# A two-layer hybrid model with routed experts on one core: the second mixer with turned output and memory heads in pairs, and weight loads issued behind the expert rows

## The chip, the cores and the metric

The kernel runs on one core of a Trainium2 chip. The metric is the time of one execution on the device in microseconds (us), as the median of several runs. The core has five engines with instruction queues of their own: TensorE (PE, with its weight loads as PEld), VectorE (DVE), ScalarE (ACT), GpSimd (POOL) and SyncE (SP), which issues most transfers. They meet only at semaphores.

## The reference

The input has 512 tokens of width 1024; there are two layers. Each layer is a mixer, an output projection with residual, and a mixture of 32 experts (two per token). The mixer of layer 0 is an attention with latent keys; that of layer 1, which the change is about, subtracts each value from the mean of the last 2, 4, 8 or 16 tokens, by group of 192 features, and multiplies each group by a matrix of its own. In both layers 256 of the 1024 columns attend to a memory of 256 rows with 4 heads. Cut to what matters:

```python
def multiscale_pool(u, w_group, scale):          # u: 512 x 768, 4 groups of 192
    for g, win in enumerate((2, 4, 8, 16)):
        outs.append((cg - shifted) / count - ug[:, :, g])    # window mean minus value
    d = jnp.stack(outs, axis=2)
    y = jnp.einsum('bsgc,gcd->bsgd', d, w_group).reshape(B, S, C)
    return y * scale

def memory_cross_attention(qc, mem_k, mem_v):    # 4 heads of 64
    s = jnp.einsum('bshd,bmhd->bhsm', q, mem_k) * (64 ** -0.5)
    p = jax.nn.softmax(s, axis=-1)
    return jnp.einsum('bhsm,bmhd->bshd', p, mem_v)

z = rmsnorm(x, g_mix[1]) @ w_in_pool[0]                     # layer 1
mix = multiscale_pool(z[..., :768], w_pool_mix[0], pool_scale[0])
xa = memory_cross_attention(z[..., 768:], mem_k, mem_v)
x = x + jnp.concatenate([mix, xa], axis=-1) @ w_o[1]
x = x + hierarchical_moe(rmsnorm(x, g_ffn[1]), ...)
return rmsnorm(x, g_final)
```

## The kernel before

The whole model is one program; each engine has its instructions written out by hand in order, and the order of the work is that order plus the semaphore waits. Activations stay in SBUF as four tiles of 128 tokens. PSUM has eight banks of 128 x 512 values, addressed as `bank(0)` to `bank(7)`. Large regions of SBUF are reused: `WE` has two slots of expert weights, `WIN` and `XN` are the third slot, `HT` and `T` are work space. What the text calls a turn is a transpose by TensorE (a product with `ident`). A product that needs the contracted dimension on the partitions needs its tokens turned first.

Two weight products per layer, the in-projection of layer 1 and both output projections, are made of three products each: weights and activations are split by ScalarE into a rounded part (`weights_hi`, `tokens_hi`) and by a subtraction into the rest (`w_pool_lo`, `w_out_lo`, `tokens_lo`).

**End of layer 0.** The experts run in 16 pairs through the three slots. A pair's rows are scattered by GpSimd to DRAM (`expert_rows`, L528). When the last scatter has landed, GpSimd raises `moe_done`, and SP reads the rows back (L399) for VectorE to add them to `X` with their weights (L1159). The same SP queue issues, ahead of that, the input weights of layer 1 (L364), the group matrices `w_mix` (L367), `pool_scale` broadcast to all partitions (L369) and the output weights of layer 1 (L395). ScalarE splits the input weights (L681), VectorE forms their rests (L989), six of eight before it adds the expert rows.

**Start of layer 1.** The normed tokens are turned in eight blocks of 128 features (L1426) into banks 0 and 1 alternately; ScalarE and VectorE empty each bank (L672, L980). The in-projection (L1448) follows, in banks 2 to 5. Its output is kept by token: `U` (768 columns) and `QC` (256, scaled).

**The second mixer.** TensorE turns `QC` (L1875), then makes the eight window products (L1885 to L1890: values times a band matrix, giving the windowed differences `dT` turned, in banks 6 and 7). ScalarE and VectorE copy them out and between these copies split the output weights, L681 and L989. Then come the scores of head 0 (L1460), the group products (L1906: `dT` as the stationary operand, output by token, 128 x 192 each), VectorE's multiplication by the broadcast scale (L1400), and the four heads one after the other (`cross_attention`): scores, exponentials (L653), turns (L1477), copies, product with the values (L1489, output by token, 128 x 64 each), division by the sum (L969). At the end all mixed tokens are turned (L1503) and split, and the output projection (L1515) runs.

Layer 0's memory heads are written otherwise: the scores of two heads at once (`mem_scores`, L1701), probabilities scaled before they are turned (L1254, L1710), and a product that gives turned output (`mem_product`, L1719), so that nothing has to be turned again. GpSimd forms the rests of layer 0's output weights (L490).

SP loads the experts of pair 0 of layer 1 once the group products are read out, and those of pair 1 once the output projection is through, since their slots are used by the mixer until then.

## Time and profile before

| what | value |
|---|---|
| median of 3 runs | 1034.63 us (1034.36 to 1036.26) |
| the profiled execution | 1035.32 us, span of the core 1033.6 us |
| granted TensorE clock, mean | 0.911 of full speed |
| PE busy | 806.6 us (78%) |
| PEld busy | 530.0 us (51%) |
| DVE busy | 308.9 us (30%) |
| ACT busy | 243.4 us (24%) |
| POOL busy | 104.8 us (10%) |
| bytes moved | 259.19 MB |

The span is the time from the first to the last instruction of the core; the execution's own time lies some microseconds around it. The busy times are sums over each engine's instructions; they overlap. The granted clock is the mean share of full speed at which TensorE was allowed to run.

### The profile page before, as it was taken

Reading aid. Unit: us, or ns where it says so; the run is one execution under the profiler, and the core shown is the slowest. Engines: PE = TensorE matmul, PEld = TensorE weight load, DVE = VectorE, ACT = ScalarE, POOL = GpSimd, SP = SyncE. Lnnn points to the kernel's source line nnn. Section 1 sums busy time; section 2 is a strip of 40 time slices with the busy share of each in tenths; the row PEclk is TensorE's granted clock in tenths of the full one; section 3 lists DMA queues with packets and bytes.
Section 4 is the critical chain, followed back from the end, with each engine's and each line's share of the span. In section 5 each row is a group of like instructions: output and inputs, shape, how many; then the busy total and the mean of one; then the engine's idle time right before and its main releaser. Section 6 shows DMA issues by size and latency. Waiting matters only on the chain. (4 is left out here: it accounts for less than half of the span.)

```text
span 1033.6 us, 11726 instructions
## 1 busy us (share of the span) xinstructions
PE 806.6 (78%) x4748; PEld 530.0 (51%) x4748; DVE 308.9 (30%) x627; ACT 243.4 (24%) x534; POOL 104.8 (10%) x149
## 2 busy tenths in 40 slices
PE   5998899897399987777704989899649998777860
PEld 3685455684355544444403878778335554444520
DVE  4156777422411110110137117232331111101006
ACT  5155666212011110110124015221201111101112
POOL 4010111100101110100020000000011111010000
PEclk9999999999599999999955989579859999999995
DMA  9500000427879999999981002400879999999936
GB/s 340 222 1 1 1 1 1 168 98 285 333 287 420 419 421 419 420 419 422 396 312 47 1 1 81 184 21 1 331 289 363 418 420 419 420 420 421 419 147 244
DMA packets 50184, 259.19 MB, mean 251 GB/s; under 512 B 13744, under 2 KB 14800, under 8 KB 24912
## 3 DMA queue, kind: packets, MB, share of 16 engines
q1 hardware_dynamic: 40688, 241.56, 57.5%
q0 software_dynamic: 9440, 16.84, 4.6%
q8 instruction: 40, 0.66, 0.3%
q14 instruction: 16, 0.13, 0.0%
HBM read 251.94 MB, written 23.20 MB: 266 GB/s over the span
## 5 line engine op out<-in xcount | busy, mean ns | idle before, releaser
L1563 PE MATMUL bank<-WE,T 128*64 128x256 f32 x1408 | 163.0, 388 | 28.1 <-DMA WE<-in_w_expert_gate_dram 13.3
L1563 PEld LDWEIGHTS bank<-WE,T 128*64 128x64 f32 x1408 | 106.3, 140 | 91.5 <-issue 33.2
L1121 DVE TENSOR_TENSOR T<-bank,T 128x256 f32<-128x256 f32 x32 | 13.6, 425 | 272.0 <-ACT T L819 272.0
L1576 PE MATMUL bank<-WE,T 128*64 128x512 f32 x352 | 80.4, 598 | 16.6 <-ACT T L826 15.0
L1563 PE MATMUL bank<-WIN,T 128*64 128x256 f32 x640 | 74.1, 387 | 18.1 <-DMA WIN<-in_w_expert_gate_dram 10.6
L528 POOL DMA_INDIRECT expert_rows<-T,SIDX x32 | 32.1, 1004 | 411.3 <-DVE T L1128 411.3
L819 ACT ACTIVATE T<-bank 128x256 f32<-128x256 f32 x32 | 12.3, 384 | 261.0 <-PE bank L1563 261.0
L1563 PEld LDWEIGHTS bank<-WIN,T 128*64 128x64 f32 x640 | 48.5, 139 | 47.2 <-issue 18.0
L1426 PE MATMUL bank<-ident,XN 128*128 128x128 f32 x112 | 25.3, 369 | 57.6 <-DVE XN L924 50.6
L519 POOL DMA_INDIRECT HT<-xn_rows,GIDX x32 | 32.7, 1021 | 320.1 <-DVE GIDX L1108 304.6
L1128 DVE COPY T<-bank 128x512 f32<-128x512 f32 x32 | 22.1, 692 | 134.7 <-PE bank L1576 134.7
L1576 PEld LDWEIGHTS bank<-WE,T 128*64 128x64 f32 x352 | 25.4, 136 | 56.4 <-issue 37.6
L1426 PEld LDWEIGHTS bank<-ident,XN 128*128 128x128 f32 x112 | 18.0, 203 | 69.8 <-DVE XN L924 44.8
L1557 PE MATMUL bank<-ident,HT 128*128 128x128 f32 x256 | 38.5, 295 | 16.1 <-DMA HT<-xn_rows,GIDX 16.1
L833 ACT ACTIVATE T<-bank 128x512 f32<-128x512 f32 x32 | 19.1, 597 | 130.9 <-PE bank L1576 130.9
L1557 PEld LDWEIGHTS bank<-ident,HT 128*128 128x128 f32 x256 | 31.9, 193 | 28.0 <-DMA HT<-xn_rows,GIDX 16.4
L1576 PE MATMUL bank<-XN,T 128*64 128x512 f32 x160 | 36.5, 598 | 9.5 <-issue 6.7
L1448 PE MATMUL bank<-WIN,HT 128*128 128x416 f32 (+1 forms) x128 | 36.3, 446 | 0.0
L1760 PE MATMUL bank<-T,WE 96*128 96x512 f32 (+3 forms) x96 | 32.0, 454 | 0.0
L621 ACT ACTIVATE XN<-X 128x1024 f32<-128x1024 f32 x16 | 16.8, 1048 | 64.1 <-DVE X L998 37.9
L1448 PEld LDWEIGHTS bank<-WIN,HT 128*128 128x128 f32 x128 | 24.2, 190 | 11.8 <-issue 10.2
L812 ACT ACTIVATE T<-bank 128x512 f32<-128x512 f32 x32 | 19.1, 597 | 42.5 <-PE bank L1557 42.5
(287 smaller groups left out, 1267.6 us busy)
## 6 DMA issues: line engine op xcount, KB each, us to landing
WE<-in_w_expert_gate_dram SPq DMA_DIRECT2D x44, 1024.0 KB, 23.0
WE<-in_w_expert_up_dram SPq DMA_DIRECT2D x44, 1024.0 KB, 24.2
WE<-in_w_expert_down_dram SPq DMA_DIRECT2D x44, 1024.0 KB, 24.8
WIN<-in_w_expert_gate_dram SPq DMA_DIRECT2D x20, 1024.0 KB, 25.4
WIN<-in_w_expert_up_dram SPq DMA_DIRECT2D x20, 1024.0 KB, 25.3
XN<-in_w_expert_down_dram SPq DMA_DIRECT2D x20, 1024.0 KB, 23.9
WE<-in_w_o_dram SPq DMA_DIRECT2D x2, 4096.0 KB, 30.5
WE<-in_w_in_pool_dram SPq DMA_DIRECT2D x1, 4096.0 KB, 39.0
```

The lines of the kernel that those rows point to most:

```text
L519: pool.indirect_dma_start(out=XG[:, b, :], out_offset=None, in_=xn_dram[l], in_offset=bass.IndirectOffsetOnAxis(ap=GIDX[:, i:i + 1], axis= ...
L528: pool.indirect_dma_start(out=y_dram[l], out_offset=bass.IndirectOffsetOnAxis(ap=SIDX[:, i:i + 1], axis=0), in_=YS[:, b, :], in_offset=Non ...
L621: act.activation(rows_of(n)[:, t, :], src[:, t, :], ACT.Square, accum_out=stat[:, t:t + 1])\
L812: act.activation(XGT[:, i % 2, 0:4, :], bank(0, 4, P), ACT.Copy).then_inc(sem("xgt_act"), 1)
L833: act.activation(YS[:, i % 2, 0:D // 2], bank(6), ACT.Copy).then_inc(sem("ys_act"), 1)
L1128: dve.tensor_copy(YS[:, i % 2, D // 2:], bank(7)).then_inc(sem("ys_dve"), 1)
L1426: ins = pe.transpose(bank(k % 2)[:, t * P:(t + 1) * P], rows_of(n)[:, t, k:D:KD], ident[:, :])
L1448: ins = pe.matmul(bank(banks_of(t, j))[:, 0:b - a], tokens[:, k, t * P:(t + 1) * P], w[:, k, a:b], start=(k == 0 and m == 0), stop=(k == K ...
L1557: yield pe.transpose(bank(k // 4)[:, (k % 4) * P:(k % 4 + 1) * P], XG[:, b, k:D:KD], ident[:, :])
L1563: ins = pe.matmul(out_[half(e), :], XGT[:, b, k, half(e)], units[e][:, k * FE:(k + 1) * FE], start=(k == 0), stop=(k == KD - 1))
L1576: ins = pe.matmul(bank(6 + j)[half(e), :], AT[:, k, half(e)], units[e][:, k * D + j * 512:k * D + (j + 1) * 512], start=(k == 0), stop=(k ...
L1760: pe.matmul(bank(b)[:, at:at + width], qT[e][0:QKD, t * P:(t + 1) * P], kT[e][0:QKD, 0:width], start=True, stop=False)
```

## The change

**Layer 1's mixer gives turned output.** The group products now have the group matrices as the stationary operand, 64 output features at a time, two in one bank, over all 512 tokens (`pooled`); the scale is applied as a per-partition factor (`pool_gain`, a small load at the program's start) when ScalarE splits the result into `mixed_hi` and VectorE into its rest. The memory heads use layer 0's functions, which get a layer argument, with buffers and banks of their own (`XP1`, `XPT1`, `X_AT`). The four heads' work is placed between the windows, the group products and the splits. The turns of the mixed tokens, `x_scores`, both `cross_attention` and the broadcast scale are gone.

```diff
-        X_AT = (4, 6, 0, 2)
+        X_AT = ((4, 6, 0, 2), (2, 4, 2, 4))
-        MIX_ORDER = (6, 7, 0, 1, 2, 3, 4, 5)
+        MIX_ORDER = ((6, 7, 0, 1, 2, 3, 4, 5), (6, 0, 1, 2, 3, 4, 5, 7))
...
+            def pooled(n):
+
+                if n >= 3:
+                    pe.wait_ge(sem("tok_lo"), 2 * KD + n - 2)
+                for c in range(2):
+                    for e in range(2):
+                        at = n * P + e * 64
+                        j = 2 * (at // GW) + c
+                        ins = pe.matmul(bank(mix_bank(1, n + 1))[e * 64:(e + 1) * 64, :],
+                                        w_mix[0:HW, j, at % GW:at % GW + 64], dT[0:HW, j, :],
+                                        start=(c == 0), stop=(c == 1))
+                ins.then_inc(sem("mix_T"), 1)
+
+            mem_scores(1, 0)
+            pe.wait_ge(sem("bands_ready"), 3 * len(WINDOWS))
+            for j in range(6):
+                windows(j)
+            mem_turn(1, 0)
+            mem_turn(1, 1)
+            for j in range(6, 2 * len(WINDOWS)):
+                windows(j)
+            mem_product(1, 0)
+            mem_scores(1, 1)
+            pe.wait_ge(sem("w_mix_in"), 16)
...
+            for n in range(MW // P):
+                pooled(n)
+            mem_turn(1, 2)
+            mem_turn(1, 3)
+            mem_product(1, 1)
             output_projection(1)
```

On ScalarE and VectorE the mixer is this order now (`mix_hi` and `mix_lo` are the two parts of the split, `windows` the copies of the window products):

```diff
+            act.wait_ge(sem("zp_full"), 2 * NT)
+            split(2, 4, w_out[1])
+            mem_exp(1, 0, (0, 1))
+            windows(0)
+            mem_exp(1, 0, (2, 3))
+            windows(2)
+            mem_exp(1, 1, (0, 1))
+            windows(4)
+            mem_exp(1, 1, (2, 3))
+            mem_turned(1, 0)
+            mem_turned(1, 1)
+            windows(6)
+            split(2, 5, w_out[1])
+            mix_hi(1, 0)
+            mem_exp(1, 2)
+            mix_hi(1, 1)
+            mix_hi(1, 2)
+            mem_exp(1, 3)
+            for n in range(3, KD - 1):
+                mix_hi(1, n)
+            split(2, 6, w_out[1])
+            split(2, 7, w_out[1])
+            mem_turned(1, 2)
+            mem_turned(1, 3)
+            mix_hi(1, KD - 1)
...
+            mem_max(1, 0)
+            mem_max(1, 1)
+            windows(1)
+            mem_scaled(1, 0)
+            windows(3)
+            mem_scaled(1, 1)
+            windows(5)
+            mem_turned(1, 0)
+            mem_turned(1, 1)
+            windows(7)
...
+            mix_lo(1, 0)
+            mem_max(1, 2)
+            mem_max(1, 3)
+            mix_lo(1, 1)
+            mix_lo(1, 2)
+            mem_scaled(1, 2)
+            mix_lo(1, 3)
+            mix_lo(1, 4)
+            mem_scaled(1, 3)
```

**Output weights of layer 1.** Four of the eight blocks of the rounded part go to the upper part of slot 0 (`OUT_HI`), and ScalarE makes them before the in-projection's copies; all eight rests are formed by GpSimd instead of VectorE, and the output projection waits for all of them.

```diff
+                    for k in range(KD):
+                        pool.wait_ge(sem("w_hi"), 2 * KD + k + 1)
+                        pool.tensor_tensor(OUT_LO[1][:, k, :], w_out[1][:, k, :], out_hi(1, k).bitcast(F32), ALU.subtract)\
+                            .then_inc(sem("w_out_lo"), 1)
...
+            for k in range(KD // 2):
+                split(2, k, w_out[1])
```

**Loads.** The output weights and the group matrices are issued behind the read-back of the expert rows; the output weights are read in rows of 4 KB per partition (eight of them) and not of 32 KB. Pair 0 of layer 1's experts waits for the last memory product (`mix_T`).

```diff
                 if l == 1:
 
-                    sp.wait_ge(sem("y_pool"), 2 * NT)
-                    sp.wait_ge(sem("pool_mixed"), 2 * NT)
+                    sp.wait_ge(sem("mix_T"), 2 * KD)
...
-                if l == 0:
-                    sp.dma_start(w_out[1].rearrange("p k n -> p (k n)"), feat(w_o[1])).then_inc(sem("w_out_in"), 16)
                 sp.wait_ge(sem("moe_done"), l + 1)
                 for t in range(NT):
                     for j in range(2):
                         sp.dma_start(YL[t][:, j, :], y_dram[l][j * S + t * P:j * S + (t + 1) * P, :])\
                             .then_inc(sem(f"yl_in_{t}"), 16)
+                if l == 0:
+
+                    sp.wait_ge(sem("gu_full"), PAIRS)
+                    sp.dma_start(w_out[1], w_o[1].rearrange("(k p) n -> p k n", p=P)).then_inc(sem("w_out_in"), 16)
```

**The turns ahead of the in-projection** go through banks 0, 1, 6 and 7 in place of 0 and 1, VectorE's arithmetic on the bands moves ahead of its copies of the in-projection's outputs, and the normed tokens behind the output projection lie in `HT` and their turned form in `XN`, which was the other way round.

```diff
+        def turn_bank(m, k):
+
+            return (0, 1, 6, 7)[k % 4] if m == 1 else k % 2
...
+                    if n == 3:
+                        if k >= 4:
+                            pe.wait_ge(sem("tok_lo"), KD + k - 3)
```

How this moves the instructions, at the places that the prediction speaks of. First SP's queue at the end of layer 0, before the change (line, operation, out<-in, shape; `in_w_o_dram` are the output weights, `expert_rows` the rows read back, `in_g_ffn_dram` the gain of the norm behind the mixer):

```order
L395 DMA WE<-in_w_o_dram 128x8192
L399 DMA HT<-expert_rows 128x1024 x4
L399 DMA T<-expert_rows 128x1024 x4
L322 DMA WR<-in_w_router_group_dram 128x8x4
L324 DMA WR<-in_w_router_expert_dram 128x8x32
L331 DMA T<-in_g_ffn_dram 128x1024
```

And the same place with the change:

```order
L398 DMA HT<-expert_rows 128x1024 x4
L398 DMA T<-expert_rows 128x1024 x4
L403 DMA WE<-in_w_o_dram 128x8x1024
L405 DMA WE<-in_w_pool_mix_dram 96x8x192
L330 DMA WR<-in_w_router_group_dram 128x8x4
L332 DMA WR<-in_w_router_expert_dram 128x8x32
L339 DMA T<-in_g_ffn_dram 128x1024
```

The output weights have moved from ahead of the eight reads to behind them, and the group matrices have joined them there.

Second, TensorE's queue in the mixer, before the change, from the scores of head 0 on (`MKV` holds the memory's keys and values; L1460 scores, L1906 group products, L1477 turns of probabilities, L1489 products with the values):

```order
L1460 MATMUL bank<-MKV,WE 128x256 x4
L1906 MATMUL bank<-WE,HT 128x192 x32
L1460 MATMUL bank<-MKV,WE 128x256 x4
L1477 MATMUL bank<-ident,WE 128x128 x8
L1460 MATMUL bank<-MKV,WE 128x256 x4
L1489 MATMUL bank<-MKV,WE 128x64 x8
L1477 MATMUL bank<-ident,WE 128x128 x8
L1460 MATMUL bank<-MKV,WE 128x256 x4
L1489 MATMUL bank<-MKV,WE 128x64 x8
L1477 MATMUL bank<-ident,WE 128x128 x8
L1489 MATMUL bank<-MKV,WE 128x64 x8
L1477 MATMUL bank<-ident,WE 128x128 x8
```

With the change, from the turns of the first two heads to the output projection's first product (L1664 turns, L1842 to L1847 windows, L1676 memory products, L1655 scores, L1859 group products, L1462 output projection):

```order
L1664 MATMUL bank<-ident,WE 128x128 x16
L1842 MATMUL bank<-T,XN 96x16
L1843 MATMUL bank<-T,XN 96x127
L1847 MATMUL bank<-T,XN 96x143 x2
L1847 MATMUL bank<-T,XN 96x128
L1676 MATMUL bank<-WE,MKV 64x512 x4
L1655 MATMUL bank<-MKV,WE 128x256 x8
L1859 MATMUL bank<-HT,WE 64x512 x24
L1664 MATMUL bank<-ident,WE 128x128 x16
L1676 MATMUL bank<-WE,MKV 64x512 x4
L1462 MATMUL bank<-weights_hi,mixed_hi 128x512
```

Two heads stand side by side in each row, six of the eight windows and the first two heads' scores lie ahead of the piece, and no turn of the mixed tokens stands between the last memory product and the output projection.

## Rows read from the trace of the kernel before

**Rows 1.** Windows: stretch, length, busy PE, PEld, DVE, ACT, POOL, clock, DMA, GB/s.

```profile
556.00:566.00 10.00, 7.42 (x30) 5.83 (x31) 5.10 (x8) 4.95 (x8) 0.00 (x0) 0.50 0.00 0
...
612.00:630.00 18.00, 14.78 (x100) 13.93 (x101) 10.79 (x25) 8.72 (x12) 0.00 (x0) 0.81 0.08 27
...
641.00:651.00 10.00, 8.53 (x48) 7.29 (x47) 4.81 (x9) 4.79 (x18) 0.00 (x0) 0.87 0.93 367
651.00:673.00 22.00, 18.44 (x74) 15.96 (x72) 4.70 (x10) 3.30 (x11) 0.00 (x0) 0.50 0.29 120
...
683.00:726.00 43.00, 43.00 (x191) 35.62 (x190) 10.58 (x18) 5.63 (x11) 0.00 (x0) 1.00 0.00 1
```

**Rows 2.** Timeline of SP's queue, end of layer 0 (start, length, what).

```profile
510.82 0.34 SPq L395 DMA_DIRECT2D WE<-in_w_o_dram  x1
533.36 1.75 SPq L399 DMA_DIRECT2D HT<-expert_rows  x4
```

**Rows 3.** DMA issues and landing (last number, us); last row: layer 1's last scatter.

```profile
WE<-in_w_in_pool_dram SPq DMA_DIRECT2D x1, 4096.0 KB, 39.0
WE<-in_w_o_dram SPq DMA_DIRECT2D x1, 4096.0 KB, 27.4
...
expert_rows<-T,SIDX POOLq DMA_INDIRECT x1, 15.1
...
expert_rows<-T,SIDX POOLq DMA_INDIRECT x1, 3.2
```

**Rows 4.** Timeline, splits and expert rows, layer 0, then layer 1's end.

```profile
524.36 7.68 ACT L681 ACTIVATE weights_hi<-WE 128x1024 fp32r<-128x1024 f32 x8 [8.07 <-DMA WE<-in_w_in_pool_dram]
...
528.86 3.49 DVE L989 TENSOR_TENSOR w_pool_lo<-WE,weights_hi 128x1024 fp32r<-128x1024 f32 x3
...
540.82 5.16 DVE L1159 SCALAR_TENSOR_TENSOR X<-HT,wtok,X 128x1024 f32<-128x1024 f32 x4 [8.48 <-DMA HT<-expert_rows]
...
1007.35 1.75 SPq L399 DMA_DIRECT2D HT<-expert_rows  x4
...
1012.10 2.60 DVE L1159 SCALAR_TENSOR_TENSOR X<-HT,wtok,X 128x1024 f32<-128x1024 f32 x2 [9.57 <-DMA HT<-expert_rows]
```

**Rows 5.** Timeline, turns of the tokens ahead of the in-projection.

```profile
560.37 1.61 DVE L980 SCALAR_TENSOR_TENSOR tokens_lo<-bank,GN,tokens_hi 128x512 fp32r<-128x512 f32 x2 [1.14 <-ACT tokens_hi L672]
...
561.17 1.97 PE L1426 MATMUL bank<-ident,XN 128*128 128x128 f32 x8 [0.71 <-DVE tokens_lo L980]
...
565.48 0.77 PE L1448 MATMUL bank<-weights_hi,tokens_hi 128*128 128x512 f32 x1
```

**Rows 6.** Timeline of TensorE, ends of the mixer stage.

```profile
612.24 1.06 PE L1875 MATMUL bank<-ident,XN 128*128 128x128 f32 x8 [0.94 <-DVE XN L1374]
616.28 0.50 PE L1885 MATMUL bank<-T,XN 128*96 128x16 f32 x2 [2.98 <-DVE T L1386]
...
682.39 0.51 PE L1515 MATMUL bank<-weights_hi,tokens_hi 128*128 128x512 f32 x1
```

**Rows 7.** Timeline of layer 0's memory heads.

```profile
67.49 2.00 PE L1701 MATMUL bank<-MKV,HT 64*128 64x256 f32 x16
...
74.67 1.23 DVE L1254 TENSOR_TENSOR WE<-WE,stat 128x1024 f32<-128x1024 f32 x1
...
80.69 1.97 PE L1710 MATMUL bank<-ident,WE 128*128 128x128 f32 x16
...
81.38 0.60 ACT L696 ACTIVATE T<-bank 128x512 f32<-128x512 f32 x1 [2.67 <-PE bank L1710]
...
83.53 1.94 PE L1719 MATMUL bank<-T,MKV 128*64 128x512 f32 x8 [0.88 <-DVE T L1262]
```

**Rows 8.** Timeline of TensorE, the starts of two windows.

```profile
624.11 0.26 PE L1885 MATMUL bank<-T,XN 128*96 128x16 f32 x2
...
625.20 0.26 PE L1885 MATMUL bank<-T,XN 128*96 128x16 f32 x2
```

**Rows 9.** Timeline of GpSimd, two differences of layer 0's output weights in a row.

```profile
167.46 5.12 POOL L490 TENSOR_TENSOR w_out_lo<-WE,weights_hi 128x1024 fp32r<-128x1024 f32 x2 [13.22 <-ACT weights_hi L681]
```

More of the change, by code:

```diff
@@ L879, in _, with windows @@
             act.activation(QCT1[:, 0, :], bank(0), ACT.Copy).then_inc(sem("u_act"), 1)
-            for j in range(0, 2 * len(WINDOWS), 2):
+            def windows(j):
                 act.wait_ge(sem("d_full"), j + 1)
@@ L883, in _ @@
                     .then_inc(sem("d_act"), 1)
-                split(2, j // 2, w_out[1])
-            for k in range(len(WINDOWS), KD):
-                split(2, k, w_out[1])
-            cross_attention(1)
-            turned(2)
+            act.wait_ge(sem("zp_full"), 2 * NT)
[23 more added lines that the diff above has]
+            mix_hi(1, KD - 1)
             norm_squares(4)
@@ L1387, in _, with windows @@
                                              op0=ALU.mult, op1=ALU.add).then_inc(sem("bands_ready"), 1)
-            for j in range(1, 2 * len(WINDOWS), 2):
+            for t in range(NT):
+                b = bank(3 + 2 * (t % 2))
+                dve.wait_ge(sem("zp_full"), 2 * t + 2)
+                dve.tensor_copy(U[:, t, 512:MW], b[:, 0:MW - 512]).then_inc(sem("u_dve"), 1)
+                dve.tensor_scalar(QC[:, t, :], b[:, MW - 512:512], XSCALE, None, ALU.mult).then_inc(sem("u_dve"), 1)
+            dve.wait_ge(sem("qcT_full1"), 2)
+            dve.tensor_copy(QCT1[:, 1, :], bank(1)).then_inc(sem("u_dve"), 1)
+            def windows(j):
                 dve.wait_ge(sem("d_full"), j + 1)
@@ L1451, in project @@
                         ins.then_inc(sem(full), 1)
-            def x_scores(l, h):
-                QCT = QCT1
-                at = slice((h % 2) * XD, (h % 2 + 1) * XD)
-                if h >= 2:
-                    pe.wait_ge(sem("x_exp"), NT * XHEADS * l + NT * (h - 1))
-                for t in range(NT):
-                    ins = pe.matmul(bank(2 * (h % 2) + t // 2)[:, (t % 2) * M:(t % 2 + 1) * M],
-                                    QCT[at, h // 2, t * P:(t + 1) * P], MK[at, h // 2, :], start=True, stop=True)
-                    if t % 2:
-                        ins.then_inc(sem("xs_full"), 1)
@@ L1493, in output_projection @@
[L1493 to L1504 removed]
+            def output_projection(l):
+                pe.wait_ge(sem("w_lo" if l == 0 else "w_out_lo"), KD)
@@ L1692, in _, with mem_scores @@
                 ins.then_inc(sem("mk_full"), 1)
-            def mem_scores(c):
-                pe.wait_ge(sem("mem_ready"), c + 1)
-                pe.wait_ge(sem("qct0"), 2 + c)
+            def mem_scores(l, c):
+                if l == 0:
+                    pe.wait_ge(sem("mem_ready"), c + 1)
+                    pe.wait_ge(sem("qct0"), 2 + c)
+                else:
+                    pe.wait_ge(sem("u_act"), NT + 1)
+                    pe.wait_ge(sem("u_dve"), 2 * NT + 1)
+                    wait(pe, "xpt_act", (XHEADS + 2) * c)
+                    wait(pe, "xpt_dve", (XHEADS + 2) * c)
+                query = (QCT0, QCT1)[l]
                 for t in range(NT):
@@ L1840, in _ @@
             keys(0)
[L1841 removed]
+            mem_product(0, 1)
             for m in range(H // 2):
@@ L1876, in _, with windows @@
                 ins.then_inc(sem("qcT_full1"), 1)
-            pe.wait_ge(sem("bands_ready"), 3 * len(WINDOWS))
-            for j in range(2 * len(WINDOWS)):
+            def windows(j):
                 g, b = j // 2, bank(6 + j % 2)[0:HW, :]
```

357 lines of the change are left out of this document (126 added, 231 removed).

## The prediction, made before the changed kernel ran

> **What bounds the kernel now.** I read the windows by stage first, then the timeline of each stage that the change touches. TensorE does most of the work, so what counts is where it stands still or runs slowly, and that is the second mixer. From the turn of the memory queries at 612.24 to the first product of the output projection at 682.39 pass 70.2 us [rows 6]. The windows show why. Until 630 TensorE is well filled, though its clock is 0.81 of full (1.00 is the 2.4 GHz level, 0.50 the 1.2 GHz one); over 651 to 673 the clock is 0.50 and VectorE and ScalarE are busy 4.7 and 3.3 of 22 us [rows 1]. That is a chain: one head after the other is turned, copied, multiplied and scaled, and at the end all mixed tokens are turned again. The output projection behind it runs without a gap at 1.00 [rows 1].
>
> A second hole lies ahead of the in-projection. The last scatter of layer 0 takes 15.1 us to land, that of layer 1 takes 3.2 [rows 3]. In layer 0 the output weights were issued at 510.82, before the read-back of the expert rows at 533.36 [rows 2], and the input weights too landed late, 39.0 us after their issue [rows 3]. VectorE begins to add expert rows at 540.82, 7.5 us after the read-back's issue; layer 1 needs 4.8 (1007.35 to 1012.10) [rows 4].
>
> The expert phases are paced by their own weight loads and start at events that move as a whole, so I carry every microsecond won before them to the end.
>
> **End of layer 0 (SP's queue).** The output weights, the mix weights and the broadcast scale no longer stand ahead of the read-back. ScalarE's eight splits of the input weights start at 524.36 and VectorE's sixth difference ends at 532.35 [rows 4]; only then is VectorE free for expert rows. The input weights keep their place behind the last expert loads, but the small rows of the mix weights and the scale do not run beside them any more. I let them land at 519; the bounds are 516 and the 524.4 of before. VectorE is then free 8 us later, at 527. The last scatter, which was issued near 517 (15.1 and about one more ahead of 533.36), now shares the engines only with the tail of the input weights: between 3.2 and 15.1 us [rows 3], and I take 5 to 6, nearer to layer 1, whose queue is empty as this one soon is. Read-back at 523, plus 4.8: 528 instead of 540.8. I give back 1 us because the second tile's rows now come barely in time. **Gain 12** (9 to 15).
>
> What is late next: the output weights are issued behind the read-back, near 527, and ScalarE wants them when the tokens are split, at about 553 (a microsecond behind the in-projection's first product, at 565.48 before [rows 5], less 13). With the 27.4 us of before [rows 3] they would land at 554; with nothing beside them I expect half of it. Price 0. The mix weights and router weights queue behind them and are wanted tens of us later.
>
> **Turning the tokens (four banks for two).** TensorE waits 0.71 us before a pair of turns, three times, until VectorE has emptied a bank [rows 5]. With four banks the pace is that of VectorE, 0.8 us a block, against TensorE's 0.98 at the low clock (1.97 for two) [rows 5]: gain 2.1, and the denser stream may raise the clock a little earlier. **Gain 2.5** (1 to 4.5). VectorE's band arithmetic and ScalarE's first four splits of the output weights (0.96 each) now lie under the in-projection; without that cover they would cost some 2 and 4 us, with it nothing.
>
> **The mixer.** TensorE's new work from 612.24 on, priced at full clock by layer 0, which has the same forms. (The trace has two records for a product in fp32, and one for a turn.) Turn of the queries 1.1 [rows 6]. Scores of two heads at once, 2.00 [rows 7], twice: 4.0. Eight windows at 1.09 (624.11 to 625.20) [rows 8]: 8.7. Turning two heads 1.97 [rows 7], twice: 3.9. Memory product of two heads 1.94 [rows 7], twice: 3.9. The 24 group products have the form of the memory product, four of which are 8 records in 1.94; in an unbroken row I estimate 1.74, the first one's latency off: six times, 10.4. Sum 32.0 us.
>
> Its waits, laid out by such durations [rows 7, 9]: 0.8 for the copies of the turned queries; 1.1 before the second head's turn (its exponentials come behind a window copy, and VectorE's scaling takes 1.23); at the end 2.2, because ScalarE runs two splits of the output weights (0.96 each, 7.68 for eight [rows 4]) and then two head copies (0.60 each) between its last group copy and the last memory product; and 0.7, since the last of those splits, at about 645.4, releases GpSimd's last difference, and the two last differences, 5.12 for two [rows 9] of which the first starts at 644.4, end at 649.5. With that the output projection starts at 649.5, 37.3 us after 612.24.
>
> That is at full clock. Before, the stage had 6.8 us at half clock within 612 to 630 (0.81 of 18 us), right behind a standstill of TensorE from 613.3 to 616.3 [rows 1, 6]; the first microsecond of it is still there, so I add 3.4. The wait of 2.2 near the end may lower it again, as the waits of 641 to 651 (0.87) led to the 0.50 behind them [rows 1]; that doubles the last memory product and the first matmuls of the projection, 3. Start near 655.9 instead of 682.4: **gain 26.5** (22 to 33). Gone are the head-by-head chain, the scaling behind each head and the turn of the mixed tokens. ScalarE and VectorE share the copies; GpSimd takes all eight differences of the output weights.
>
> A rule of the Trainium skill speaks against these differences on GpSimd. The Trainium skill's page "SBUF — State Buffer" (two separate sides) says that GpSimd and VectorE share a port pair under an exclusive lock when a VectorE operation has two SBUF inputs, and that the loser waits for the whole instruction. By that rule each of the two last differences could wait for one VectorE operation of that kind, which the third rival prices. No row here shows a wait of that kind by itself.
>
> **Pair 0 of layer 1's experts** is now loaded when the last memory product is done, not in mid-mixer. The 640s show what it takes: 367 GB/s [rows 1], so 6.3 MB in 17 us, under an output projection of 43. Price 0. One more small load at the start: I allow 0.5, a choice.
>
> **Sum.** 12 + 2.5 + 26.5 - 0.5 = 40.5. The profiled span of 1033.6 becomes 993.1; that execution took 1035.3, 0.7 above the median of 1034.6, which becomes 994.1.
>
> **Rivals.**
> - *The front does not move.* If the scatter is held by the 4 MB of input weights, as it was by the output weights, it lands at 532 again and the 12 us are gone: 1006. For it: those weights were in the queue, too, when the scatter took 15.1. Against: they end some us after the scatter's issue, and the output weights made up most of what ran behind. The Trainium skill's page "DMA: Bandwidth & Descriptors" (queues, rings and completion order) says that each DMA engine takes turns between queues packet by packet; by that a scatter waits for a big packet at each of its own for as long as such weights are queued, and only then. Chance 0.12.
> - *The clock stays low from mid-mixer on*, as over 651 to 673. The work from the last two windows on (2.2 + 1.9 + 2.0 + 10.4 + 2.0 + 1.9) is 20 us at full clock; doubled, less what hid in waits, it costs 17: 1011. Against: TensorE's stream is much denser. Chance 0.14.
> - *GpSimd's differences gate the projection.* Each of the last two waits for VectorE, or they run at 3.5 us: 3 us more, 997. Chance 0.07.
> - *Slower than before.* The output weights land late: ScalarE's four splits stand ahead of its copies of the in-projection's outputs, and TensorE has only two pairs of banks for these. This costs one us for each beyond about 553, and turns into a loss beyond 594, 67 us after the issue, where the longest landing of such a load was 39.0 [rows 3]. Chance 0.03.
>
> **Numbers.** My forecast has 0.64, its own range being 983 to 1003 (gains of 9 + 1 + 22 to 15 + 4.5 + 33, less 0.5). Down to 980 and up to 1007 the range also takes in the first and third rivals, and leaves out most of the second. A measurement of this kernel tells 0.2% (2 us) from no change. Faster 0.96, within 0.01, slower 0.03.
>
> **What would show it.** Right: the last scatter of layer 0 lands in 5 to 8 us, VectorE adds expert rows near 528, the turns of the tokens have no 0.7 us waits, and the output projection starts some 43 us after the query turn, with the clock mostly at 1.00 in between. Wrong: a read-back still issued near 533; the windows of the mixer at 0.50; a wait of the projection's first product for GpSimd of several us; ScalarE waiting for the output weights ahead of its copies; an expert phase of layer 1 that got longer.

## The result, and the profile after

The changed kernel takes 987.03 us (985.5 to 988.81, 4 runs), the kernel before 1035.22 us on the same chip (1034.36 to 1036.26, 4 runs). The ratio is 0.9535, with a 95% interval of 0.9515 to 0.9555: 48.2 us less, where 40.5 were forecast. The profiled execution took 985.5 us, its span is 983.7.

Five events cut the span into the stages of the forecast: the issue of the last scatter of layer 0 (S), the start of the turns of the last token tile (B), the in-projection (P), the turn of the memory queries (Q) and the output projection (O). Each is the start of a row of the timeline.

| profiled execution | S | B | P | Q | O | S to B | B to Q | Q to O |
|---|---|---|---|---|---|---|---|---|
| before | 517.14 | 556.39 | 565.48 | 612.24 | 682.39 | 39.25 | 55.85 | 70.15 |
| changed | 516.22 | 544.58 | 549.72 | 596.53 | 633.15 | 28.36 | 51.95 | 36.62 |

Of the 49.9 us between the two spans, 0.9 lie ahead of S, 10.9 in S to B, 3.9 in B to Q, 33.5 in Q to O, and 0.7 behind O. The first and the last of these can't be put down to the change, as the table of the experiments will show.

**The front.** SP's queue in the changed kernel, to be held against [rows 2]:

```profile
522.46 1.77 SPq L398 DMA_DIRECT2D HT<-expert_rows  x4
...
526.33 0.49 SPq L403 DMA_DIRECT2D WE<-in_w_o_dram  x1
```

DMA issues of the changed kernel, the last number being the time to landing, against [rows 3]:

```profile
WE<-in_w_in_pool_dram SPq DMA_DIRECT2D x1, 4096.0 KB, 36.0
...
WE<-in_w_o_dram SPq DMA_DIRECT2D x1, 4096.0 KB, 19.7
HT<-expert_rows SPq DMA_DIRECT2D x4, 512.0 KB, 4.8
...
expert_rows<-T,SIDX POOLq DMA_INDIRECT x1, 5.1
```

Timeline of the changed kernel, ScalarE's splits of the input weights and VectorE's rows from its differences of them on, against [rows 4]:

```profile
520.70 7.68 ACT L666 ACTIVATE weights_hi<-WE 128x1024 fp32r<-128x1024 f32 x8 [5.33 <-DMA WE<-in_w_in_pool_dram]
...
521.78 7.32 DVE L967 TENSOR_TENSOR w_pool_lo<-WE,weights_hi 128x1024 fp32r<-128x1024 f32 x6 [6.33 <-ACT weights_hi L666]
529.03 5.15 DVE L1137 SCALAR_TENSOR_TENSOR X<-HT,wtok,X 128x1024 f32<-128x1024 f32 x4
...
551.88 4.55 DVE L967 TENSOR_TENSOR w_pool_lo<-WE,weights_hi 128x1024 fp32r<-128x1024 f32 x2
```

And VectorE's last two differences in the kernel before:

```profile
567.25 2.35 DVE L989 TENSOR_TENSOR w_pool_lo<-WE,weights_hi 128x1024 fp32r<-128x1024 f32 x2
```

The scatter lands in 5.1 us, the read-back leaves at 522.46 instead of 533.36, and the adds of expert rows begin at 529.03 instead of 540.82. No wait stands in brackets behind that row any more: VectorE comes straight from its sixth difference, and that chain starts at 520.70, when the input weights have landed. So these weights now bound this place, not the rows. The two late differences, though, take 4.55 us, where before two took 2.35.

**Turns, in-projection and mixer.** TensorE's timeline of the changed kernel, against [rows 5, 6]; in brackets the wait and who ended it:

```profile
544.58 5.38 PE L1421 MATMUL bank<-ident,XN 128*128 128x128 f32 x29 [0.99 <-DVE XN L935]
549.72 0.48 PE L1444 MATMUL bank<-weights_hi,tokens_hi 128*128 128x512 f32 x1
...
556.57 0.47 PE L1444 MATMUL bank<-weights_hi,tokens_hi 128*128 128x512 f32 x1 [1.83 <-DVE w_pool_lo L967]
...
596.53 1.06 PE L1832 MATMUL bank<-ident,XN 128*128 128x128 f32 x8 [0.94 <-DVE XN L1367]
598.47 2.00 PE L1655 MATMUL bank<-MKV,WE 64*128 64x256 f32 x16 [0.87 <-DVE WE L1369]
...
609.16 1.09 PE L1664 MATMUL bank<-ident,WE 128*128 128x128 f32 x8 [1.09 <-DVE WE L1232]
...
616.16 10.52 PE L1859 MATMUL bank<-HT,WE 96*64 96x512 f32 x48
626.62 1.97 PE L1664 MATMUL bank<-ident,WE 128*128 128x128 f32 x16
630.34 1.94 PE L1676 MATMUL bank<-WE,MKV 128*64 128x512 f32 x8 [1.76 <-ACT WE L681]
633.15 0.50 PE L1462 MATMUL bank<-weights_hi,mixed_hi 128*128 128x512 f32 x1 [0.88 <-POOL w_out_lo L587]
```

Its windows, with the columns of [rows 1]; the clock is the third number from the end:

```profile
545.00:551.00 6.00, 6.00 (x35) 5.79 (x34) 4.77 (x7) 5.24 (x9) 0.00 (x0) 0.69 0.69 94
551.00:596.00 45.00, 42.77 (x188) 34.80 (x186) 16.01 (x25) 6.14 (x8) 11.45 (x4) 1.00 0.00 0
596.53:633.15 36.62, 32.01 (x216) 20.47 (x216) 21.44 (x33) 22.80 (x54) 9.37 (x4) 1.00 0.05 15
633.00:676.00 43.00, 42.85 (x189) 35.49 (x190) 10.30 (x17) 5.34 (x10) 0.10 (x1) 1.00 0.39 159
```

The whole mixer stage of the kernel before, from the turn of the queries to the output projection:

```profile
612.24:682.39 70.15, 59.65 (x313) 53.14 (x313) 32.99 (x60) 25.90 (x57) 0.00 (x0) 0.71 0.27 105
```

Between 596.53 and 633.15 four waits are left, 0.87, 1.09, 1.76 and 0.88: 4.6 us, and 32.0 of work. The clock is 1.00 from 551 to 676, where the mixer stage had 0.81, 0.87 and 0.50 before [rows 1].

So the 33.5 us of the mixer have three parts. TensorE was idle 10.5 us of the stage before and is idle 4.6 now: 5.9. Its busy time before was 59.65 us, a good part of it at half clock: 26.0 us from 651 to 682.39 (0.50), and parts of 616.3 to 624 (0.69) and of 646 to 651 (0.73). As an estimate from these shares, the half clock made 16 to 17 of the 59.65. The rest, some 11 us, is work that is gone. About half of the mixer's gain is the clock.

The turns of the tokens have no 0.7 us waits. Pair 0's weights load from 633 on, under the output projection, whose 43 us are as long as before.

### The profile page after: what moved, and what is told of

It is laid out like the page before. It is cut to its first block and busy times, and to the rows that moved or that the text cites. A ratio compares the mean times of both kernels' runs of the same rounds, so it can differ in the third digit from the quotient of the medians.

```text
span 983.7 us, 11498 instructions
## 1 busy us (share of the span) xinstructions
PE 773.0 (79%) x4652; PEld 494.4 (50%) x4652; DVE 307.1 (31%) x611; ACT 243.1 (25%) x534; POOL 135.6 (14%) x158
## 5 line engine op out<-in xcount | busy, mean ns | idle before, releaser
L1510 PE MATMUL bank<-WIN,T 128*64 128x256 f32 x640 | 72.4, 381 | 19.7 <-DMA WIN<-in_w_expert_gate_dram 10.7
L1510 PEld LDWEIGHTS bank<-WIN,T 128*64 128x64 f32 x640 | 47.5, 137 | 48.2 <-issue 18.1
L820 ACT ACTIVATE T<-bank 128x512 f32<-128x512 f32 x32 | 19.1, 597 | 130.5 <-PE bank L1523 130.5
L1462 PE MATMUL bank<-w_out_lo,mixed_hi 128*128 128x512 f32 x128 | 49.8, 389 | 0.0
L1421 PE MATMUL bank<-ident,XN 128*128 128x128 f32 x80 | 16.9, 359 | 41.7 <-DVE XN L935 31.2
L1462 PE MATMUL bank<-weights_hi,mixed_hi 128*128 128x512 f32 x96 | 37.6, 391 | 0.9 <-POOL w_out_lo L587 0.9
L1421 PEld LDWEIGHTS bank<-ident,XN 128*128 128x128 f32 x80 | 13.0, 204 | 46.1 <-DVE XN L935 33.8
L497 POOL TENSOR_TENSOR w_out_lo<-WE,weights_hi 128x1024 fp32r<-128x1024 f32 x8 | 19.2, 2410 | 83.3 <-ACT weights_hi L666 83.3
```

Of the source, the lines that this page charges most:

```text
L497: pool.tensor_tensor(OUT_LO[0][:, k, :], w_out[0][:, k, :], W_HI[:, k, :].bitcast(F32), ALU.subtract)\
L820: act.activation(YS[:, i % 2, 0:D // 2], bank(6), ACT.Copy).then_inc(sem("ys_act"), 1)
L1421: ins = pe.transpose(bank(turn_bank(int(n == 3), k))[:, t * P:(t + 1) * P], rows_of(n)[:, t, k:D:KD], ident[:, :])
L1462: ins = pe.matmul(bank(2 + n % 4), a[:, k, t * P:(t + 1) * P], w[:, j * 512:(j + 1) * 512], start=(i == 0 and m == 0), stop=(i == KD - 1 a ...
L1510: ins = pe.matmul(out_[half(e), :], XGT[:, b, k, half(e)], units[e][:, k * FE:(k + 1) * FE], start=(k == 0), stop=(k == KD - 1))
```

## The experiments

Each run gave the same five events. S differs by up to 3.4 us between executions that have the same layer 0, and the stretch from O to the end of the span by 2.7 (350.6 to 353.2). So I compare stages, and give the measured times beside them. The runs come from three chips; "changed, again" and the three below it share one.

| run | S | B | P | Q | O | S to B | B to Q | Q to O | median us |
|---|---|---|---|---|---|---|---|---|---|
| before, load order only | 518.96 | 547.34 | 556.44 | 601.85 | 671.58 | 28.38 | 54.51 | 69.73 | 1025.7 |
| output weights first, 4 KB | 517.50 | 550.83 | 556.77 | 603.20 | 639.82 | 33.33 | 52.37 | 36.62 | 993.18 |
| output weights first, 32 KB | 517.60 | 555.30 | 560.58 | 607.34 | 643.96 | 37.70 | 52.04 | 36.62 | 997.46 |
| two banks | 518.53 | 546.89 | 555.98 | 602.40 | 639.03 | 28.36 | 55.51 | 36.63 | 992.19 |
| query standstill | 518.78 | 547.17 | 552.24 | 599.14 | 640.74 | 28.39 | 51.97 | 41.60 | 993.53 |
| second heads last | 518.56 | 546.94 | 552.01 | 598.89 | 642.63 | 28.38 | 51.95 | 43.74 | 995.27 |
| GpSimd later | 515.81 | 544.18 | 550.13 | 594.89 | 631.52 | 28.37 | 50.71 | 36.63 | 987.0 |
| splits early | 515.53 | 543.90 | 549.95 | 596.31 | 631.15 | 28.37 | 52.41 | 34.84 | 984.93 |
| changed, again | 515.85 | 544.23 | 550.23 | 596.57 | 633.19 | 28.38 | 52.34 | 36.62 | 986.06 |
| three differences late | 515.92 | 543.50 | 548.58 | 601.24 | 637.87 | 27.58 | 57.74 | 36.63 | 993.31 |
| three edits | 518.96 | 546.19 | 551.77 | 597.28 | 632.12 | 27.23 | 51.09 | 34.84 | 983.12 |
| five edits | 516.61 | 544.24 | 549.90 | 595.38 | 628.70 | 27.63 | 51.14 | 33.32 | 983.03 |

### The load order alone

```diff
-                    sp.dma_start(w_out[1]...), w_mix, scale_b     (ahead of the read-back)
                     YL[t] <- y_dram                               (the read-back)
+                    sp.dma_start(w_out[1]...), w_mix, scale_b     (behind it, form unchanged)
```

> The kernel before, with one part of the change alone: the output weights, the mix weights and the broadcast scale of layer 1 are issued behind the read-back of the expert rows; turns, mixer and the form of these loads stay as before. Theory 1 (these loads held the last scatter, and through it the read-back): the last scatter of layer 0 lands in about 5 us instead of 15.1, the read-back is issued near 522.5, VectorE adds expert rows near 529, and the time falls by 11 to 12 us, to 1023. Theory 2 (the front gain of the changed kernel came from elsewhere, such as the 4 KB rows of its output weights): the scatter still takes over 10 us and the time stays within 3 us of before.

Ratio to before 0.9903 (0.987 to 0.9935), 9.2 us less. S to B is 28.38 us, as in the changed kernel (28.36), and the scatter takes 5.1: the queue order alone makes the whole front gain, 10.9 us. The rows of 4 KB play no part in it. The mixer keeps its 70 us. The time gained is 2 us less than the 11 to 12 expected; in the profiled execution S lies 1.8 us later than before, and the stretch behind O is 2.0 longer.

### What holds the scatter: bytes or packets

```diff
+                if l == 0:
+                    sp.wait_ge(sem("gu_full"), PAIRS)
+                    sp.dma_start(w_out[1], w_o[1].rearrange("(k p) n -> p k n", p=P))...
                 sp.wait_ge(sem("moe_done"), l + 1)
```

> The changed kernel with the output weights issued ahead of the read-back again, still in rows of 4 KB; the mix weights stay behind it. Theory 1 (what counts is how many bytes stand queued when the last scatter is issued): the scatter takes some 13 to 15 us, the read-back goes out near 531, and the time is 9 to 11 us above the changed kernel, 997. Theory 2 (what counts is how long one packet holds an engine ahead of each small one of the scatter: before, one of 32 KB took 1.22 us): with 4 KB rows the scatter takes 5 to 8 us, and the time is within 3 us of the changed kernel's 987.

> As the run with the output weights ahead of the read-back, but loaded as before in rows of 32 KB to a partition, which puts other rows of the weights under each index, so the output is not the reference's. Both theories expect the scatter at 13 to 15 us again and the read-back near 531, 9 to 11 us above the changed kernel: 997. Together with the 4 KB form it tells bytes from packet size.

DMA issues with 4 KB rows, then with 32 KB rows (time to landing last):

```profile
WE<-in_w_o_dram SPq DMA_DIRECT2D x1, 4096.0 KB, 22.2
HT<-expert_rows SPq DMA_DIRECT2D x4, 512.0 KB, 7.8
...
expert_rows<-T,SIDX POOLq DMA_INDIRECT x1, 7.0
```

```profile
WE<-in_w_o_dram SPq DMA_DIRECT2D x1, 4096.0 KB, 21.8
HT<-expert_rows SPq DMA_DIRECT2D x4, 512.0 KB, 5.3
...
expert_rows<-T,SIDX POOLq DMA_INDIRECT x1, 15.0
```

The same 4 MB land in the same 22 us, but the scatter takes 15.0 us beside rows of 32 KB and 7.0 beside rows of 4 KB. Between 519 and 524 the weights' queue moved 1.75 MB in 418 packets with the short rows and 1.70 MB in 57 with the long ones; apart from the values read, nothing else differs between the two runs. So packet size sets what the scatter waits. It isn't the whole price, though. With 4 KB rows S to B is 5.0 us longer than in the changed kernel, with 32 KB rows 9.3; the medians are 6.2 and 10.4 above 987.03. Of the 5.0 the scatter has 1.9; the rest is the read-back itself (7.8 against 4.8), which now runs beside the weights. VectorE's timeline of the 4 KB run shows it:

```profile
535.22 5.15 DVE L1138 SCALAR_TENSOR_TENSOR X<-HT,wtok,X 128x1024 f32<-128x1024 f32 x4 [4.91 <-DMA HT<-expert_rows]
```

The first theory failed on the scatter and the second on the time; the run with 32 KB rows came as both expected. The rule that the forecast weighed from the Trainium skill, "DMA: Bandwidth & Descriptors" (queues, rings and completion order), of an engine taking turns between queues packet by packet, agrees with the 7.0 against 15.0.

### Two banks for the turns

```diff
-            return (0, 1, 6, 7)[k % 4] if m == 1 else k % 2
+            return k % 2
-                        if k >= 4:
-                            pe.wait_ge(sem("tok_lo"), KD + k - 3)
+                        if k >= 2:
+                            pe.wait_ge(sem("tok_lo"), KD + k - 1)
```

> The changed kernel with two banks instead of four for the turned tokens of layer 1. Theory 1 (the forecast, banks alone): waits of about 0.7 us come back before three of the turns, and the time is 2 to 2.5 us above the changed kernel's 987. Theory 2 (the denser stream also let the clock rise before the in-projection, and not a microsecond or two into it): the rise comes after the projection's first matmul, which costs 1 to 2 us more, 3.5 to 4.5 in all, less what the wait of 1.83 us for VectorE's last differences hides, since TensorE then comes to them later.

TensorE's timeline of this run:

```profile
...
554.35 1.97 PE L1421 MATMUL bank<-ident,XN 128*128 128x128 f32 x8 [0.71 <-DVE tokens_lo L958]
555.98 0.78 PE L1444 MATMUL bank<-weights_hi,tokens_hi 128*128 128x512 f32 x1
...
562.46 0.47 PE L1444 MATMUL bank<-weights_hi,tokens_hi 128*128 128x512 f32 x1 [0.64 <-DVE w_pool_lo L967]
```

B to Q is 3.6 us longer than in the changed kernel, 3.2 longer than in its second profile; B to P is 9.09 again, as before. The matmuls of the projection begin in the slow form (0.78), and the wait for the late differences shrinks from 1.83 to 0.64. So the second theory holds in the stage: waits and an earlier rise of the clock, less what the stall takes back. The three profiles with two banks have 9.09 to 9.10 from B to P, the eleven with four banks 5.07 to 6.05. The median is 5.2 above 987.03, of which S, 2.3 later in the profile, is no part of the edit.

### A standstill behind the turn of the queries

```diff
+            for _ in range(3):
+                link(dve.tensor_copy(QCT1[:, 1, :], bank(1)))
             dve.tensor_copy(QCT1[:, 1, :], bank(1)).then_inc(sem("u_dve"), 1)
```

> The changed kernel; VectorE copies the second half of the turned memory queries four times instead of once (0.69 us each), so TensorE stands some 3 us after the turn of the queries instead of 0.87, as it did before the change. Theory 1 (the forecast's 3.4 us: such a standstill right behind the in-projection is followed by a stretch at half clock): the copies cost 2.1 us and the slow stretch 3.4 more, 992.5. Theory 2 (the half clock of before had another cause, such as the thinner stream of its windows): 2.1 us more, 989.1, with the granted clock at 1.00 all through the mixer.

TensorE's timeline of this run:

```profile
603.25 3.78 PE L1657 MATMUL bank<-MKV,WE 64*128 64x256 f32 x16 [3.05 <-DVE WE L1371]
```

And its windows:

```profile
603.00:609.00 6.00, 5.75 (x26) 4.78 (x27) 2.68 (x5) 1.02 (x4) 0.76 (x1) 0.50 0.01 3
609.00:614.00 5.00, 5.00 (x47) 5.00 (x47) 2.68 (x4) 3.27 (x11) 0.00 (x0) 0.99 0.00 0
```

The wait is 3.05 us instead of 0.87, and behind it the scores take 3.78 instead of 2.00, at clock 0.50. Q to O grows by 4.98 us, 2.18 of it the wait and 2.8 the slow stretch. This is the dip of [rows 1], made again in the changed kernel by nothing but the wait. Both parts of the first theory came, with 2.8 where it had 3.4.

### The second heads behind the group products

```diff
-            mem_scores(1, 1)
             ...
             for n in range(MW // P):
                 pooled(n)
+            mem_scores(1, 1)
             mem_turn(1, 2)
```

> The changed kernel with the scores of the second two memory heads behind the 24 group products instead of ahead of them, and ScalarE's and VectorE's work on them put behind that of the groups. TensorE's work is the same; it now waits for the maxima, exponentials and scaling of both heads (some 2.8 and 1.0 us) and 0.7 for the copies, where it waited 1.8 and 0.9 near the end. By the durations of the changed kernel the output projection starts 2 us later. Theory 1 (waits of 2 to 3 us near the end of the mixer lower the clock, as the forecast's second 3 us assumed): 5 to 8 us more than 987, with 0.5 in the windows behind the group products. Theory 2 (they do not): 2 to 3 us more, with the clock at 1.00.

TensorE's timeline, then the window on the turns, the product and the end of the wait behind them:

```profile
634.51 3.67 PE L1659 MATMUL bank<-ident,WE 128*128 128x128 f32 x16 [5.62 <-DVE WE L1232]
639.02 3.68 PE L1671 MATMUL bank<-WE,MKV 128*64 128x512 f32 x8 [0.83 <-issue]
```

```profile
634.00:643.00 9.00, 7.66 (x25) 4.51 (x26) 3.15 (x5) 1.46 (x3) 0.00 (x0) 0.50 0.00 1
```

Q to O is 7.1 us longer. Waits make 3.8 of it (5.62 + 0.83 against 1.76 + 0.88), more than the 2 I expected: both heads' chains run ahead of either turn. Half clock makes 3.4 (3.67 and 3.68 instead of 1.97 and 1.94). The median is 8.2 us above 987.03, just above the 5 to 8 of the first theory. Interleaving the heads with the groups is thus worth 7 us in the stage, half of it through the clock.

### GpSimd later

```diff
                     band_matrices()
+                    pool.wait_ge(sem("w_lo"), 2 * KD)
```

> The changed kernel; GpSimd begins its differences of the output weights only when VectorE has made its last two differences of the input weights. Theory 1 (the two share something in SBUF: VectorE took 4.55 us for two beside GpSimd, 2.35 without it): VectorE's two take 2.35 again, the wait of 1.83 us inside the in-projection is gone, and the time falls by 1.8 us, to 985.2. Theory 2 (VectorE was slow for another reason, or the wait moves to a later place): no difference.

VectorE's timeline of this run:

```profile
551.86 2.35 DVE L968 TENSOR_TENSOR w_pool_lo<-WE,weights_hi 128x1024 fp32r<-128x1024 f32 x2
...
554.71 4.49 DVE L1357 SCALAR_TENSOR_TENSOR T<-T 128x16 f32<-128x16 f32 x4
```

The two differences take 2.35 us again, and the wait inside the in-projection is gone: P to Q is 44.76, not 46.81. The slowness moves to what now runs beside GpSimd (554.30 on), four operations on 128x16, 4.49 us. Before, with GpSimd idle, this group was:

```profile
L1381 DVE SCALAR_TENSOR_TENSOR T<-T 128x16 f32<-128x16 f32 x4 | 0.4, 169 | 0.0
```

The four are not slowed alike. Two take 0.16 us, as with GpSimd idle, and two take over 2 us. Timeline, those two and GpSimd's differences beside them, each by itself:

```profile
554.30 2.40 POOL L588 TENSOR_TENSOR w_out_lo<-WE,w_out_hi 128x1024 fp32r<-128x1024 f32 x1 [17.94 <-DVE w_pool_lo L968]
554.71 2.02 DVE L1357 SCALAR_TENSOR_TENSOR T<-T 128x16 f32<-128x16 f32 x1
556.66 2.42 POOL L588 TENSOR_TENSOR w_out_lo<-WE,w_out_hi 128x1024 fp32r<-128x1024 f32 x1
556.74 2.37 DVE L1357 SCALAR_TENSOR_TENSOR T<-T 128x16 f32<-128x16 f32 x1
```

Each slow one ends within 0.03 us of the end of the difference that began just ahead of it (556.73 and 556.70, 559.11 and 559.08). It is a matter of whole instructions, not of bandwidth. In the changed kernel the same alternation shows: VectorE's first late difference takes 1.21 us, its second 3.42, from 553.01 on, while GpSimd's first (3.35 from 551.99) ends at 555.34, 1.09 us ahead of VectorE's end. By the Trainium skill, "SBUF — State Buffer" (two separate sides), the engine that starts first keeps the ports that VectorE and GpSimd share for its whole instruction, and the other waits, when VectorE's operation has two SBUF inputs. The 2.02 and 2.37 us here agree with that.

Of the 2.05 us that P to Q is shorter, B to P took 0.8 back (5.95 instead of 5.14; the second profile of the changed kernel has 6.00 there), and the median of 987.0 shows no gain where 1.8 us were expected: within the spread of these runs the time can't confirm what the stage shows.

### ScalarE's last splits early

```diff
             split(2, 5, w_out[1])
+            split(2, 6, w_out[1])
             mix_hi(1, 0)
+            split(2, 7, w_out[1])
...
-            split(2, 6, w_out[1])
-            split(2, 7, w_out[1])
             mem_turned(1, 2)
```

> The changed kernel with ScalarE's last two splits of the output weights put into its idle places around 613 and 615 us, instead of between the last group copy and the copies of the turned heads. By the timeline of the changed kernel the copies no longer wait for them, so the last memory product waits 0.9 us (for VectorE's copies) instead of 1.76, and GpSimd's last two differences are over before it, so the projection's wait of 0.88 is gone: 1.7 us less, 985.3. Rival: the splits delay the copies of the group products, or GpSimd's earlier differences slow VectorE's scaling of the second two heads: 0 to 1 us more than 987.

TensorE's timeline of this run:

```profile
629.28 1.94 PE L1676 MATMUL bank<-WE,MKV 128*64 128x512 f32 x8 [0.92 <-ACT WE L681]
631.15 0.50 PE L1462 MATMUL bank<-weights_hi,mixed_hi 128*128 128x512 f32 x1
```

Q to O is 34.84, 1.78 less; both waits went as laid out. The median is 2.1 us below 987.03, 1.1 below the changed kernel's second measurement; the ratio of 0.9524 (0.9493 to 0.9556) overlaps with both, so the time alone doesn't show the gain.

### Together with the changed kernel once more

> The changed kernel once more, unedited, beside the three that follow, so that these are compared with it on one chip: 987 us within 1.

986.06 us (985.74 to 986.22, 5 runs), ratio 0.9518 (0.9494 to 0.9542).

The next run makes VectorE's third-last difference late too:

```diff
-                    for k in range(KD - 2):
+                    for k in range(KD - 3):
...
-            for k in range(KD - 2, KD):
+            for k in range(KD - 3, KD):
```

> The changed kernel with three instead of two of VectorE's differences of the input weights made behind the turns of the tokens, so that it comes to the expert rows one difference (1.22 us) earlier. Theory 1 (in the changed kernel VectorE, not the landing of the rows, sets the start of these adds: they start straight behind its sixth difference): the adds start 1 to 1.2 us earlier, the in-projection too, and the third late difference is still in time for the projection's sixth step, except that GpSimd's differences slow it: a stall of 1.8 us grows to some 3. The sum is 0 to 1.2 us less. Rival: the rows land later than 528 us and the adds wait for them, no gain at the front and a longer stall: 1 us more.

VectorE's timeline, TensorE's timeline, and a window of this run:

```profile
527.49 2.64 DVE L1137 SCALAR_TENSOR_TENSOR X<-HT,wtok,X 128x1024 f32<-128x1024 f32 x2
530.47 2.61 DVE L1137 SCALAR_TENSOR_TENSOR X<-HT,wtok,X 128x1024 f32<-128x1024 f32 x2 [0.35 <-DMA HT<-expert_rows]
...
550.73 7.83 DVE L967 TENSOR_TENSOR w_pool_lo<-WE,weights_hi 128x1024 fp32r<-128x1024 f32 x3
```

```profile
555.40 0.48 PE L1444 MATMUL bank<-weights_hi,tokens_hi 128*128 128x512 f32 x1 [2.38 <-DVE w_pool_lo L967]
...
558.70 0.77 PE L1444 MATMUL bank<-weights_hi,tokens_hi 128*128 128x512 f32 x1 [2.36 <-DVE w_pool_lo L967]
```

```profile
560.00:567.00 7.00, 7.00 (x23) 5.55 (x23) 4.49 (x12) 0.60 (x1) 3.13 (x2) 0.70 0.00 0
```

VectorE starts on the expert rows 1.2 us earlier after S, as the first theory had it, then waits 0.35 for rows, and the front gains 0.8 us. But three differences take 7.83 us beside GpSimd, TensorE waits twice, 2.38 and 2.36, and the clock falls inside the projection. The time is 7.3 us above the changed kernel beside it; both theories missed that. Two edits and then four make this one pay:

> Three edits together: three late differences of VectorE, GpSimd's first difference of the output weights held until these are done, and ScalarE's last two splits of the output weights early. Expected: the stall inside the in-projection gone (2 us less in that stage), the adds of the expert rows 1 us earlier, the mixer 1.8 us shorter as it was in the run with the early splits alone: 4.5 to 5 us less than the changed kernel. Rival: the three late differences, 3.5 us behind the turns, are late for the projection's sixth to eighth steps, which keeps 1 to 2 us of it.

> The three edits of the run before, and two in the order of the mixer: the seventh window goes between the turns of the first two memory heads, with VectorE's copy of the sixth window ahead of its second scaling; and the last four group products go behind the turns of the second two heads, ahead of their memory product. By the timelines this removes the wait of 1.1 us for the second head's scaling and the one of 0.9 us for the copies of the turned heads: the mixer takes 32.8 us from the turn of the queries to the output projection where the early splits left 34.8, and the time is 2 us below the run before. Rival: the group product behind the turns waits for its bank, or the second two heads' scaling is now late for their turns: 0 to 1 us of it comes.

The order of the mixer in the second of these:

```diff
             mem_turn(1, 0)
+            windows(6)
             mem_turn(1, 1)
-            for j in range(6, 2 * len(WINDOWS)):
-                windows(j)
+            windows(7)
...
-            for n in range(MW // P):
+            for n in range(MW // P - 1):
                 pooled(n)
             mem_turn(1, 2)
             mem_turn(1, 3)
+            pooled(MW // P - 1)
```

TensorE's timeline of the run with five edits:

```profile
608.17 1.09 PE L1666 MATMUL bank<-ident,WE 128*128 128x128 f32 x8 [0.16 <-DVE WE L1234]
...
628.70 0.50 PE L1464 MATMUL bank<-weights_hi,mixed_hi 128*128 128x512 f32 x1
```

With GpSimd held, the same three late differences take 3.49 us and the stall is 0.20. From S to O the three edits need 4.2 us less than the changed kernel's second profile (113.16 against 117.34) and the five 5.2 less (112.09). The times: 983.12 us (0.9494, 0.9467 to 0.9521) and 983.03 us (0.9489, 0.9464 to 0.9513), both 3.0 below the 986.06. Both fall short of what was expected: 2.9 us less in the time instead of 4.5 to 5, and then 0.1 instead of 2. The intervals of these ratios overlap with the changed kernel's, too, and the 1.5 us that the mixer is shorter with five edits than with three can't be seen in the time. The version with five edits has the lowest median here, level with the one with three.

## Why the forecast came out as it did, point by point

- **Front: right in place, 12 forecast, 10.9 came.** The scatter (5.1, forecast 5 to 6), the read-back (522.5, forecast 523) and the adds (529.0, forecast 528) came as laid out, and the load order alone gives all of it. The remaining 0.9 of the 11.8 at B lies ahead of S, and S varies by 3.4 us among unedited layers 0: no part of the change. I gave back 1 us for the second tile's rows; they caused no wait. Instead VectorE's own differences come last: the input weights were there at 520.7, not at the 519 that I let them land at.
- **Output weights late: price 0, right.** They were issued at 526.33 and landed 19.7 us later, at 546.0; ScalarE splits them from 550.84 without a wait. I had expected half of 27.4 for the landing, so the slack was 4.8 us and not the 12 of the forecast; the price held all the same.
- **Turns: 2.5 forecast, 3.95 in the stage, 3.1 in the second profile.** The term was mis-sized, inside its range of 1 to 4.5. The bank waits went, and the clock rose ahead of the projection (0.69 over 545 to 551) where I had allowed "a little".
- **In-projection: the price of nothing failed.** I let VectorE's band arithmetic and GpSimd's first differences run under it for free. The band arithmetic was free; GpSimd's differences slowed VectorE's last two from 2.35 to 4.55 us, and TensorE waited 1.83 (1.33 in the second profile). The rule on the port lock was in the forecast, but priced at the mixer's end only, where VectorE has no such operation beside GpSimd. Holding GpSimd back removed the wait.
- **Mixer at full clock: right.** Forecast were 32.0 of work and 4.8 of waits; 32.0 and 4.6 came. These terms add up to 36.8; the 37.3 of the forecast comes from GpSimd's end at 649.5, which its waits of 2.2 and 0.7 don't reach, so 0.5 us of it has no term. Measured are 36.6.
- **The clock in the mixer: the step that failed.** I added "3.4" because "the first microsecond of it is still there" and "3" for the wait of 2.2 near the end. Neither came: 1.00 throughout. The cause I had in mind is real, as a wait of 3.05 us brings back 2.8 us of slow work, and one of 5.62 brings 3.4. But the change shortens that wait to 0.87 and leaves 1.76 and 0.88 at the end, and these lower nothing. I charged the price of a long standstill for a short one. With it the mixer's gain of 33.5 came out just above its own range of 22 to 33.
- **Pair 0 and the small load: price 0 and 0.5.** The load of pair 0 ran under the output projection, which kept its 43 us. A price of the small load can't be told apart from the spread of S.
- **The sum.** In the profiles 49.9 us came where 40.5 were forecast. The mixer gave 7.0 more (6.4 by the clock), B to Q 1.4 more, the front 1.1 less; 0.9 ahead of S and the 1.2 between the 0.7 behind O and the 0.5 given up lie within the spread of those stretches. In the medians it is 48.2. The time lies inside the range because that range was wide.
- **Rivals.** The front moved; the clock didn't stay low; the output weights weren't late. GpSimd's differences gated the output projection by 0.88, not by 3; the lock that this rival went by was real, but it acted in the in-projection.

## What to carry to other kernels

Price a clock loss by the standstills that remain, not by the one that stood there before; where a chain of waits is broken up, the clock loss goes with it. Here it was about as much as the waits or more: 2.2 us of added wait brought 2.8 of slow work, 3.8 brought 3.4, and in the mixer the clock gave back 16 to 17 us (an estimate) beside 5.9 of waits. Small transfers on the end path wait for the large packets queued beside them: issue big loads behind the read-back, and where they must run beside it, give them short rows. And when GpSimd's and VectorE's tensor operations on SBUF come to overlap, look at the place where VectorE's result is wanted first, not only at the end.

## What the runs showed of the hardware that I had not expected

- The same 4 MB beside a scatter cost it 7.0 us in rows of 4 KB and 15.0 in rows of 32 KB, with equal landing (22.2 and 21.8).
- Beside GpSimd's differences VectorE's four operations on 128x16 took 4.2 to 4.5 us instead of 0.4, and it was two of them that waited, 2.0 and 2.4 us, each until a difference of GpSimd ended. Its reductions of the scores out of PSUM, beside a difference of GpSimd (598.82 to 601.17), kept the 0.69 us that they take without one.
- Two waits of 2.38 and 2.36 us, 3.3 us apart, lowered the clock in the middle of a dense projection; 1.83 alone did not.
- The same turns ahead of the in-projection took 5.14 us from B to P in one execution of the changed kernel and 6.00 in another: the moment at which the clock rises isn't fixed by the program. What sets it stays open.
